# A transformer pair on one core: output projection begun inside the last attention head's scores

## Chip, core and metric

One core of one Trainium2 chip runs the whole program. The metric is device time in microseconds (us); before the change it was 2165.75 us, the median of 3 timed runs. Everything below is about the last 170 us of one execution, and mostly about 50 us in it.

## What is computed

The program runs two transformer blocks one after the other. The part that matters here is the second block's differential attention over 1024 latent rows and 256 context rows, with 8 heads of width 128, and the projection behind it:

```python
s = jnp.einsum('bqhzd,bkhzd->bhzqk', q, k)
p = jax.nn.softmax(s, axis=-1)
a = p[:, :, 0] - lam * p[:, :, 1]
o = jnp.einsum('bhqk,bkhe->bqhe', a, v)
...
of = of * lax.rsqrt(jnp.mean(of * of, axis=-1, keepdims=True) + SUBLN_EPS) * subln_gain * (1.0 - lambda_init)
y = (of * jax.nn.silu(z)) @ w_out
...
rms_norm(x_lat + gt[:, None, :] * y, final_gain)
```

Heads are independent up to `w_out`, which sums over all of them. All products are float32, each done as three products of a high and a low half (hi*hi, lo*hi, hi*lo).

## The kernel before, in words

Each engine has its own hand-written list of instructions, and semaphores order them. `differential_attention` (L2616) holds the lists of all five. A head has two parts, and the same two function names, `scores` and `values`, stand in the list of each engine.

**Scores** is 16 slots, one for each of 8 blocks of 128 queries times 2 maps; even slots are map 0, odd ones map 1. In a slot PE multiplies q by 1280 keys (`score`, L3488: six matmuls) into banks 0 to 2 (map 0) or 3 to 5 (map 1). DVE takes the row maximum (`maxes`, L3231), ACT the exponential with the row sum (`prob`, L3002), and that frees the banks for the score two slots on. When both maps of a block are there, DVE forms two ratios (`ratios`, L3240 and L3242) and the combined weights (`combine`, L3248), and POOL scales them (L2870). DVE's order in block qb is: maximum of map 0, ratios and combination of block qb-1, maximum of map 1. In block 2 DVE also gates the second half of the head before, with two operations on SBUF operands (`gated`, L3260 and L3263).

Between the scores PE has other work: a unit is one of 8 contraction steps of a projection (`contract`, three matmuls, L2609 to L2611). In the last head there is no next head to project for, so its list `z_alone` (L2649) has only the 16 units of z, in bank 6 (first half of the rows) and bank 7 (second half), spread over slots 0 to 9. ACT copies z out after the last unit of each half (`z_copy`, L3008). Slots 10 to 15 hold only scores.

**Values** is 20 steps, 10 tiles of keys for each of 2 halves of the queries. In step n PE turns the weights of tile n+2 with four transposes (`turn`, L3515), through banks 7, 6 and 5 in rotation; ACT copies the turned block out (`hi`, L3040), DVE takes the rest of it (`lo`, L3253), and PE multiplies by v (`times_v`, L3525 to L3528, bank 0 or 3).

**The output projection** has 8 tiles of 128 rows with 8 contraction steps each. One such unit, `out_unit(t, k)`, is six matmuls of 512 columns (L3573) into two banks. It needs the rows k of `w_out` and the output features of head k, each as a high and a low half. Inside the last head they are made beside the rest: ACT rounds weights 0 to 3 (L3072) and features (L3076), POOL subtracts the low halves of these weights and of features 0 to 3 (L2884, L2888, two SBUF operands each), and DVE does the others. `OUT_STEPS` (L2685) puts 11 units of tiles 0 and 1 into the steps of the last head's values; the rest of tiles 0 and 1 and tiles 2 to 7 follow after the loop. `OUT_BANKS` (L2705) gives the banks of tiles 0 to 3 and, in turn, of 4 to 7. `out_wait` (L3547) holds what each unit waits for.

SP loads `w_out` 0 to 3 before the last head's scores, features 0 to 4 once z is finished (its list first stores the second half of the head before, which waits for `gated`), and the others after the last score.

Of the kernel before, what the change touches and what calls it, by code (L numbers as in the profile page):

```python
# [2615 lines left out]
def differential_attention(core, ph, mix_at, lead):  # L2616
# [12 lines left out]
    CONTEXT = 2  # L2629
    TURN_BANK, O_BANK, SS_BANK, VT_BANK = (7, 6, 5), (0, 3), (4, 7), (4, 2, 6)  # L2630
    TURNS = len(TURN_BANK)
    VT = ((0, 4), (4, 4), (8, 2))

# [14 lines left out]
    z_and_v = spread([(p, k, 0.5 if p == 7 else 0.75 if p == 5 else 1.0) for p in range(5, 10) for k in range(KT)], 16)  # L2648
    z_alone = spread([(p, k, 1.0) for p in range(5, 7) for k in range(KT)], 10) + [[] for _ in range(6)]  # L2649
    ended = lambda slots: {n: p for n in range(16) for p, k in slots[n] if k == KT - 1}  # L2650
# [3 lines left out]
    if True:  # L2654
# [29 lines left out]

        OUT_STEPS = {0: (0, 0), 3: (0, 1), 6: (0, 2), 9: (0, 3), 11: (0, 4), 12: (0, 5), 14: (0, 6), 15: (1, 0), 16: (1, 1),  # L2685
                     17: (1, 2), 18: (1, 3)}

        ROW_STEPS, REST_STEPS = {3: 4, 6: 5, 9: 6, 14: 7}, {5: 4, 8: 5, 11: 6}
        FEATURE_STEPS = {0: 2, 2: 3, 4: 4, 7: 5, 9: 6}
        out_hi, out_lo, out_raw = {}, {}, {}  # L2690
# [13 lines left out]

        OUT_BANKS = ((1, 1), (0, 4), (5, 1), (3, 4))  # L2705

# [42 lines left out]
        with nc.Block() as block:  # L2749
# [111 lines left out]
            def _(pool):  # L2861
# [4 lines left out]
                def scores(h, tail, more):  # L2866
                    for qb in range(8):
                        pool.wait_ge(s["comb"], h * 8 + qb + 2)
                        pool.nop(nofuse=True)
                        pool.tensor_scalar(pr[:, qb, :], pr[:, qb, :], rr[:, qb % 2, 0:1], 1.0, ALU.mult, ALU.mult)\  # L2870
                            .then_inc(s["scaled"], 1)
                        if qb == 4 and more:
                            ws.subtract_lo(pool, h + 1, "q")
                        if qb in (2, 3, 4, 5) and not more:
                            out_w_lo(qb - 2)
                        if qb == 6 and not more:
                            feature_lo(0)

# [12 lines left out]
                def values(h, more):  # L2891
                    if not more:
                        for k in range(1, POOL_FEATURES):
                            feature_lo(k)
                        for k in range(ACT_ROWS, KT):
                            out_w_lo(k)
# [39 lines left out]
            def _(act):  # L2936
# [48 lines left out]
                def log_of_mean(h, g):  # L2985
                    act.wait_ge(s["ss_done"], 2 * h + g + 1)
                    act.activation(rt[:, :], ps[SS_BANK[g]][:, :], ACT.Ln, scale=1.0 / P, bias=core.eps[:, 1:2])\
                       .then_inc(s["ln"], 1)
# [46 lines left out]
                def hi(h, n):  # L3035
                    act.wait_ge(s["pt_turned"], STEPS * (h + 1) + n + 1)
                    act.wait_ge(s["pv_done"], STEPS * h + n + 1)
                    if n == 2:
                        act.wait_ge(s["comb"], h * 8 + 9)
                    act.activation(turned_hi(n), ps[TURN_BANK[n % TURNS]][:, :], ACT.Copy).then_inc(s["pt_hi"], 1)  # L3040

                def scores(h, tail, more):
                    pieces = ended(z_and_v if more else z_alone)
                    for slot in range(16):
# [18 lines left out]
                        if slot == 9 and more:  # L3063
                            ws.round_hi(act, h + 1, "q")
                        if slot in (2, 4, 6, 8) and not more:
                            out_w_hi(slot // 2 - 1)
                        if slot in (12, 14) and not more:
                            feature_hi(slot // 2 - 6)

# [122 lines left out]
            def _(dve):  # L3192
# [58 lines left out]
                def lo(h, n):  # L3251
                    dve.wait_ge(s["pt_hi"], STEPS * h + n + 1)
                    dve.tensor_tensor(turned_lo(n), ps[TURN_BANK[n % TURNS]][:, :], turned_hi(n).bitcast(F32),  # L3253
                                      ALU.subtract).then_inc(s["pt_lo"], 1)
# [185 lines left out]
            def _(pe):  # L3440
# [62 lines left out]
                def turn(h, n, more):  # L3503
# [5 lines left out]
                    elif n == 0:  # L3509
                        pe.wait_ge(s["z_copied"], 2 * h + 2)  # L3510
                    if n == 2:
                        pe.wait_ge(s["prob1"], h * 8 + 9)
                    pe.wait_ge(s["pt_lo"], STEPS * h + n + 1)
                    for b in range(4):
                        last = pe.transpose(ps[TURN_BANK[n % TURNS]][:, b * P:(b + 1) * P],  # L3515
                                            pr[:, 4 * g + b, kt * P:(kt + 1) * P], core.ident[:, :])
# [14 lines left out]
                def squares(h, g):  # L3531
                    pe.wait_ge(s["o_copied"], 2 * (2 * h + g) + 3)
                    pe.matmul(ps[SS_BANK[g]][:, :], ones[:, :], rt[:, :], start=True, stop=True)\
                      .then_inc(s["ss_done"], 1)

                def scores(h, tail, more):
                    for slot in range(16):
# [3 lines left out]
                        for p, k in (z_and_v if more else z_alone)[slot]:  # L3541
                            if p < 7:
                                contract(h, p, k, not tail)
                            else:
                                contract_v(h + 1, p - 7, k)

                def out_wait(t, k):  # L3547
# [6 lines left out]
                    if k == 0 and t == 0:  # L3554
                        pe.wait_ge(s["prob0"], 8 * HEADS2 + 1)
                    if k == 0 and t == 1:
# [97 lines left out]
                heads(pe, scores, values)  # L3654
                out_unit(1, 4)
                squares(LAST, 1)
                out_unit(0, 7)
                for k in range(5, KT):
                    out_unit(1, k)
# [126 lines left out]
```

## Time and profile before

| | us |
|---|---|
| timed runs, median (lowest, highest) | 2165.75 (2158.82, 2165.77) |
| the profiled execution's own time | 2162.08 |
| its span, first to last instruction | 2160.3 |
| last head, scores: first score to first turned block | 1993.46 to 2037.02 |
| last head, values: to the last multiplication by v | 2037.02 to 2080.19 |
| projection after the loop, to the end of the span | 2080.19 to 2160.3 |

All times are counted from the start of the span. The profiled execution has 1.8 us outside its span. It is 3.7 us below the median of the three timed runs, which themselves lie 6.95 us apart.

### The profile page before, as it was taken

Reading aid. Unit: us, or ns where it says so; the run is one execution under the profiler, and the core shown is the slowest. Engines: PE = TensorE matmul, PEld = TensorE weight load, DVE = VectorE, ACT = ScalarE, POOL = GpSimd, SP = SyncE. Lnnn points to the kernel's source line nnn. Section 1 sums busy time; section 2 is a strip of 40 time slices with the busy share of each in tenths; the row PEclk is TensorE's granted clock in tenths of the full one; section 3 lists DMA queues with packets and bytes.
Section 4 is the critical chain, followed back from the end, with each engine's and each line's share of the span. In section 5 each row is a group of like instructions: output and inputs, shape, how many; then the busy total and the mean of one; then the engine's idle time right before and its main releaser. Section 6 shows DMA issues by size and latency. Waiting matters only on the chain.

```text
span 2160.3 us, 29344 instructions
## 1 busy us (share of the span) xinstructions
PE 2075.2 (96%) x9996; PEld 1695.4 (78%) x9996; DVE 1399.5 (65%) x1874; ACT 1042.9 (48%) x1677; POOL 762.5 (35%) x503
## 2 busy tenths in 40 slices
PE   6999999979999999999999999999999999999898
PEld 5887877758778888888887877878878888878687
DVE  5545656556587655666445578786868777786863
ACT  4434555554342333332224265666665666666741
POOL 2212232266355545444444532322222222222520
PEclk9999999989999999999999999999999999999899
DMA  3110000024224332236445531101011101102322
GB/s 122 44 40 30 11 29 29 30 86 138 79 98 146 117 117 105 90 117 219 153 144 176 188 124 40 40 30 53 24 44 44 39 29 39 39 32 85 118 79 88
DMA packets 59365, 175.51 MB, mean 81 GB/s; under 512 B 7568, under 2 KB 7984, under 8 KB 59168
## 3 DMA queue, kind: packets, MB, share of 16 engines
q1 hardware_dynamic: 55728, 161.81, 21.8%
q0 software_dynamic: 3568, 12.81, 1.8%
q8 instruction: 40, 0.66, 0.1%
q14 instruction: 29, 0.24, 0.0%
HBM read 144.44 MB, written 29.89 MB: 81 GB/s over the span
## 4 chain that ended last, share of the span: by engine, by line
PE 50%; issue 12%; DVE 9%; ACT 2%; POOL 2%; DMA 1%; SPq 0%; DVEq 0%; POOLq 0%; ACTq 0%
PE psum L1726 16%; PE psum L2473 9%; PE psum L3573 4%; PE psum L1487 3%; PE psum L2609 3%; PE psum L2610 3%; PE psum L2611 3%; PE psum L2549 3%; PE psum L2550 3%; DVE diff_neg_max L3231 2%; DVE diff_probs L3248 1%; POOL diff_rope_sin L2864 1%; POOL w_lo L2596 1%; PE psum L3515 1%; DMA gu_w_next<-in_w_gu 1%
## 5 line engine op out<-in xcount | busy, mean ns | idle before, releaser
L3002 ACT ACTIVATE diff_probs<-psum,diff_neg_max 128x1280 f32<-128x1280 f32 x128 | 170.3, 1330 | 114.4 <-DVE diff_neg_max L3231 113.3
L3231 DVE TENSOR_REDUCE diff_neg_max<-psum 128x1 f32<-128x1280 f32 x128 | 189.3, 1486 | 42.7 <-PE psum L2550 42.5
L2609 PE MATMUL psum<-h_hi,w_hi 128*128 128x512 f32 x480 | 192.0, 400 | 2.9 <-DVE h_lo L1574 2.8
L2610 PE MATMUL psum<-h_lo,w_hi 128*128 128x512 f32 x480 | 189.1, 394 | 0.0
L2611 PE MATMUL psum<-h_hi,w_lo 128*128 128x512 f32 x480 | 188.9, 394 | 0.0
L2870 POOL TENSOR_SCALAR diff_probs<-diff_probs,diff_recip 128x1280 f32<-128x1280 f32 x64 | 85.7, 1339 | 260.2 <-DVE diff_probs L3248 260.2
L2277 DVE TENSOR_TENSOR down_a_lo<-down_feat,down_a_hi 128x512 fp32r<-128x512 f32 x42 | 102.5, 2441 | 114.5 <-ACT down_a_hi L2178 112.5
L395 PE MATMUL psum<-h_hi,w_hi 128*128 128x512 f32 x368 | 152.5, 414 | 9.5 <-POOL w_lo L384 7.5
L1702 POOL TENSOR_TENSOR gu_p_lo<-gu_p_whole,gu_p_hi 128x512 fp32r<-128x512 f32 x84 | 123.2, 1487 | 85.3 <-ACT gu_p_hi L1694 85.3
L2549 PE MATMUL psum<-diff_k_hi_lo,diff_q_hi_twice 128*128 128x512 f32 (+1 forms) x384 | 143.3, 373 | 8.4 <-ACT diff_probs L3002 8.0
L397 PE MATMUL psum<-h_hi,w_lo 128*128 128x512 f32 x368 | 145.1, 394 | 0.0
L396 PE MATMUL psum<-h_lo,w_hi 128*128 128x512 f32 x368 | 145.0, 394 | 0.0
L2034 POOL TENSOR_TENSOR w_lo<-down_w_raw,w_hi 128x1024 fp32r<-128x1024 f32 x40 | 95.8, 2396 | 123.6 <-ACT w_hi L2177 123.6
L384 POOL TENSOR_TENSOR w_lo<-w_whole,w_hi 128x1024 fp32r<-128x1024 f32 x25 | 62.8, 2514 | 213.0 <-ACT w_hi L379 212.7
L1726 PE MATMUL psum<-h_hi,gu_p_hi 128*128 128x512 f32 x336 | 131.4, 391 | 2.7 <-ACT gu_silu_first L1741 2.4
L2550 PE MATMUL psum<-diff_k_hi_lo,diff_q_lo_twice 128*128 128x512 f32 (+1 forms) x384 | 132.8, 361 | 0.0
L1702 POOL TENSOR_TENSOR gu_p_lo<-gu_w_next,gu_p_hi 128x512 fp32r<-128x512 f32 x63 | 91.4, 1456 | 112.4 <-ACT gu_p_hi L1694 112.4
L1726 PE MATMUL psum<-h_lo,gu_p_hi 128*128 128x512 f32 x336 | 130.8, 389 | 0.0
L1726 PE MATMUL psum<-h_hi,gu_p_lo 128*128 128x512 f32 x336 | 130.8, 389 | 0.0
L2596 POOL TENSOR_TENSOR w_lo<-w_whole,w_hi 128x1024 fp32r<-128x1024 f32 x30 | 73.0, 2434 | 162.2 <-ACT w_hi L2591 114.9
L2177 ACT ACTIVATE w_hi<-down_w_raw 128x1024 fp32r<-128x1024 f32 x40 | 42.4, 1061 | 143.1 <-PE psum L2473 132.0
L2609 PEld LDWEIGHTS psum<-h_hi,w_hi 128*128 128x128 f32 x480 | 90.9, 189 | 22.8 <-DVE h_lo L1574 4.2
(452 smaller groups left out, 5654.2 us busy)
## 6 DMA issues: line engine op xcount, KB each, us to landing
down_w_raw<-in_w_down SPq DMA_DIRECT2D x44, 512.0 KB, 3.6
gu_w_next<-in_w_gu SPq DMA_DIRECT2D x42, 512.0 KB, 4.4
w_whole<-in_da_w_in SPq DMA_DIRECT2D x30, 512.0 KB, 3.6
gu_ada_w<-in_ada_w SPq DMA_DIRECT2D x24, 512.0 KB, 3.7
w_whole<-in_w_in SPq DMA_DIRECT2D x23, 512.0 KB, 3.5
kept_hid<-gu_hid SPq DMA_DIRECT2D x44, 256.0 KB, 2.2
down_feat<-kept_hid SPq DMA_DIRECT2D x44, 256.0 KB, 4.2
diff_rope_half<-in_rope SPq DMA_DIRECT2D x17, 512.0 KB, 4.1
```

The source lines that it names most:

```text
L395: pe.matmul(out, wh, rh, start=(k == 0), stop=False)
L397: last = pe.matmul(out, wl, rh, start=False, stop=(k == KT - 1))
L1702: pool.tensor_tensor(self.w_lo[q][:, :], src, self.w_hi[q][:, :].bitcast(F32), ALU.subtract).then_inc(self.s["lo"], 1)
L1726: last = pe.matmul(out, w[:, o], a[:, k, :], start=(q in self.FIRST and k == 0 and m == 0), stop=(k == self.PARTS - 1 and m == 2), skip_gr ...
L2473: last = pe.matmul(core.ps[2 * t + c][:, :], features(g, stop, b)[f][:, t * P:(t + 1) * P], weights(g, first, stop, b)[w][:, c * 512:(c + ...
L2549: pe.matmul(out, self.q_hi[:, z, queries], self.k[:, z, keys], start=True, stop=False)
L2550: return pe.matmul(out, self.q_lo[:, z, queries], self.k[:, z, keys], start=False, stop=True)
L2609: pe.matmul(out, wh, rh, start=(k == 0), stop=False)
L2610: pe.matmul(out, wh, rl, start=False, stop=False)
L2611: last = pe.matmul(out, wl, rh, start=False, stop=(k == KT - 1))
L3002: act.activation(dst, core.psum[:, 1536 * z:1536 * z + NKEY], ACT.Exp, bias=nm[:, qb % 2, z:z + 1], accum_out=rs[:, qb % 2, z:z + 1]).then ...
L3231: dve.tensor_reduce(nm[:, qb % 2, z:z + 1], core.psum[:, 1536 * z:1536 * z + NKEY], AX.X, ALU.max, negate=True).then_inc(s[f"max{z}"], 1)
```

## The change

The z units of the last head are put into slots 0 to 6 (16 units over 7 slots, 3, 2, 2, 3, 2, 2, 2, where before 10 slots held 2, 2, 1, 2, 1, 2, 2, 1, 2, 1). Slots 14 and 15 get one unit each of the output projection's tile 0, which now uses banks 6 and 7, z's, after its copies. The turned blocks of the last head go through banks 1, 2 and 5, which the scores used, and the sums of squares through 4 and 5. Ten units instead of 11 remain in the steps of values, each up to three steps earlier, and four instead of five behind the loop before tile 2. ACT rounds weights 0 to 3 after slots 1, 3, 5, 7 (before: 2, 4, 6, 8) and features 0 to 2 after slots 9, 11, 13 (before: 12 and 14 for two of them, step 0 for the third), and POOL takes the low halves in blocks 1 to 4 and 5 to 7 (before: weights in 2 to 5, one feature in 6, the rest in values).

```diff
+    LAST_TURN_BANK, LAST_SS_BANK = (1, 2, 5), (4, 5)
     TURNS = len(TURN_BANK)
+    is_last = lambda h: isinstance(h, int) and h == HEADS2 - 1
+    turn_bank = lambda h, n: (LAST_TURN_BANK if is_last(h) else TURN_BANK)[n % TURNS]
+    squares_bank = lambda h, g: (LAST_SS_BANK if is_last(h) else SS_BANK)[g]
...
-    z_alone = spread([(p, k, 1.0) for p in range(5, 7) for k in range(KT)], 10) + [[] for _ in range(6)]
+    z_alone = spread([(p, k, 1.0) for p in range(5, 7) for k in range(KT)], 7) + [[] for _ in range(9)]
...
-        OUT_STEPS = {0: (0, 0), 3: (0, 1), 6: (0, 2), 9: (0, 3), 11: (0, 4), 12: (0, 5), 14: (0, 6), 15: (1, 0), 16: (1, 1),
-                     17: (1, 2), 18: (1, 3)}
+        OUT_SLOTS = {14: (0, 0), 15: (0, 1)}
+        OUT_STEPS = {2: (0, 2), 5: (0, 3), 8: (0, 4), 11: (0, 5), 12: (0, 6), 14: (1, 0), 15: (1, 1), 16: (1, 2),
+                     17: (1, 3), 18: (1, 4)}
...
-        FEATURE_STEPS = {0: 2, 2: 3, 4: 4, 7: 5, 9: 6}
+        FEATURE_STEPS = {2: 3, 4: 4, 7: 5, 9: 6}
...
-        OUT_BANKS = ((1, 1), (0, 4), (5, 1), (3, 4))
+        OUT_BANKS = ((6, 1), (0, 4), (1, 1), (3, 2))
...
                        if qb == 4 and more:
                            ws.subtract_lo(pool, h + 1, "q")
-                        if qb in (2, 3, 4, 5) and not more:
-                            out_w_lo(qb - 2)
-                        if qb == 6 and not more:
-                            feature_lo(0)
+                        if qb in (1, 2, 3, 4) and not more:
+                            out_w_lo(qb - 1)
+                        if qb in (5, 6, 7) and not more:
+                            feature_lo(qb - 5)
...
                     if not more:
-                        for k in range(1, POOL_FEATURES):
+                        for k in range(3, POOL_FEATURES):
                             feature_lo(k)
...
                             ws.round_hi(act, h + 1, "q")
-                        if slot in (2, 4, 6, 8) and not more:
-                            out_w_hi(slot // 2 - 1)
-                        if slot in (12, 14) and not more:
-                            feature_hi(slot // 2 - 6)
+                        if slot in (1, 3, 5, 7) and not more:
+                            out_w_hi(slot // 2)
+                        if slot in (9, 11, 13) and not more:
+                            feature_hi(slot // 2 - 4)
...
                         pe.wait_ge(s["v_copied"], 3 * h + 6)
                     elif n == 0:
-                        pe.wait_ge(s["z_copied"], 2 * h + 2)
+                        pe.wait_ge(s["prob0"], h * 8 + 9)
...
                                 contract_v(h + 1, p - 7, k)
+                        if not more and slot in OUT_SLOTS:
+                            out_unit(*OUT_SLOTS[slot])
...
                     if k == 0 and t == 0:
-                        pe.wait_ge(s["prob0"], 8 * HEADS2 + 1)
+                        pe.wait_ge(s["z_copied"], 2 * LAST + 2)
...
                 heads(pe, scores, values)
-                out_unit(1, 4)
+                out_unit(1, 5)
                 squares(LAST, 1)
                 out_unit(0, 7)
-                for k in range(5, KT):
+                for k in range(6, KT):
                     out_unit(1, k)
```

`hi`, `lo`, `turn`, `squares` and `log_of_mean` read `turn_bank(h, n)` and `squares_bank(h, g)` in place of the two tuples.

## Rows read from the trace of the kernel before

**Rows 1.** Page: the span.
```profile
span 2160.3 us, 29344 instructions
```
**Rows 2.** Chain of waits from 2045 on: start, us, what.
```profile
2048.49 1.38 PE psum L3573 x6
...
2082.65 70.78 PE psum L3573 x312
```
**Rows 3.** Stretches: us, busy PE, PEld, DVE, ACT, POOL, granted clock, DMA.
```profile
2023.70:2025.10 1.40, 1.35 (x6) 1.05 (x6) 1.24 (x3) 1.40 (x2) 0.97 (x1) 0.95 1.00 363
...
2028.50:2037.00 8.50, 6.92 (x18) 5.46 (x19) 7.69 (x9) 6.03 (x10) 5.25 (x3) 0.50 0.18 73
...
2040.26:2045.50 5.24, 4.98 (x18) 3.95 (x19) 4.11 (x6) 2.46 (x5) 3.46 (x3) 0.67 0.93 367
2045.50:2081.50 36.00, 36.00 (x189) 29.44 (x188) 24.55 (x27) 22.09 (x34) 16.48 (x9) 1.00 0.09 33
```
**Rows 4.** DVE in order of time: start, us, line, operation, tiles.
```profile
2004.25 2.88 DVE L3231 TENSOR_REDUCE diff_neg_max<-psum 128x1 f32<-128x1280 f32 x2
...
2010.60 0.74 DVE L3260 SCALAR_TENSOR_TENSOR diff_rstd<-diff_o,subg,diff_rstd 128x512 f32<-128x512 f32 x1
2011.37 0.69 DVE L3263 TENSOR_TENSOR diff_rstd<-diff_rstd,diff_silu_z 128x512 f32<-128x512 f32 x1
...
2018.52 0.74 DVE L3242 SCALAR_TENSOR_TENSOR diff_neg_lam_ratio<-diff_recip,neglam,diff_row_sum 128x1 f32<-128x1 f32 x1
...
2037.26 1.49 DVE L3231 TENSOR_REDUCE diff_neg_max<-psum 128x1 f32<-128x1280 f32 x1
...
2041.12 1.55 DVE L3248 SCALAR_TENSOR_TENSOR diff_probs<-diff_probs,diff_neg_lam_ratio,diff_probs 128x1280 f32<-128x1280 f32 x1
2042.59 1.28 DVE L3253 TENSOR_TENSOR diff_pt_lo<-psum,diff_pt_hi 128x512 fp32r<-128x512 f32 x2
```
**Rows 5.** PE in order of time: start, us, line; in brackets idle before, releaser.
```profile
2003.29 0.40 PE L2609 MATMUL psum<-h_hi,w_hi 128*128 128x512 f32 x1
...
2003.98 0.44 PE L2549 MATMUL psum<-diff_k_hi_lo,diff_q_hi_twice 128*128 128x512 f32 x1
...
2034.72 0.80 PE L2549 MATMUL psum<-diff_k_hi_lo,diff_q_hi_twice 128*128 128x512 f32 x1 [0.90 <-ACT diff_probs L3002]
...
2041.17 0.70 PE L3573 MATMUL psum<-w_hi,h_hi 128*128 128x512 f32 x2 [0.26 <-issue]
...
2044.40 1.05 PE L3515 MATMUL psum<-ident,diff_probs 128*128 128x128 f32 x4
...
2046.05 0.60 PE L3515 MATMUL psum<-ident,diff_probs 128*128 128x128 f32 x4
...
2047.19 0.60 PE L3515 MATMUL psum<-ident,diff_probs 128*128 128x128 f32 x4
```
**Rows 6.** POOL in order of time, same columns as PE.
```profile
2009.44 1.34 POOL L2870 TENSOR_SCALAR diff_probs<-diff_probs,diff_recip 128x1280 f32<-128x1280 f32 x1 [3.61 <-DVE diff_probs L3248]
...
2016.86 2.38 POOL L2884 TENSOR_TENSOR w_lo<-w_whole,w_hi 128x1024 fp32r<-128x1024 f32 x1
...
2031.86 1.33 POOL L2870 TENSOR_SCALAR diff_probs<-diff_probs,diff_recip 128x1280 f32<-128x1280 f32 x1 [1.77 <-DVE diff_probs L3248]
2033.16 2.36 POOL L2884 TENSOR_TENSOR diff_out_w_lo<-diff_out_w_whole,diff_out_w_hi 128x1024 fp32r<-128x1024 f32 x1
```
**Rows 7.** An earlier stage: DVE, then POOL in order of time, then L2864's durations (min/median/max).
```profile
1271.71 3.43 DVE L2202 TENSOR_TENSOR hid<-hid,down_ln_f 128x1024 f32<-128x1024 f32 x2
...
1271.89 2.16 POOL L2864 TENSOR_TENSOR diff_rope_sin<-diff_rope_sin,diff_rope_half 128x512 f32<-128x512 f32 x1 [3.11 <-DVE diff_rope_sin L3337]
...
L2864 POOL TENSOR_TENSOR diff_rope_sin<-diff_rope_sin,diff_rope_half x32: 1279/1294/2164, 1271.9 to 1983.2; 128x512 f32<-128x512 f32 x32
```
**Rows 8.** ACT in order of time: one rounding.
```profile
2014.82 1.05 ACT L3072 ACTIVATE diff_out_w_hi<-diff_out_w_whole 128x1024 fp32r<-128x1024 f32 x1
```
**Rows 9.** DMA issues from 1985 to 2090: KB each, median us to landing.
```profile
out_feat_whole<-kept_o_feat SPq DMA_DIRECT2D x7, 512.0 KB, 6.1
```

More of the change, by code:

```diff
@@ L2986, in log_of_mean @@
                     act.wait_ge(s["ss_done"], 2 * h + g + 1)
-                    act.activation(rt[:, :], ps[SS_BANK[g]][:, :], ACT.Ln, scale=1.0 / P, bias=core.eps[:, 1:2])\
+                    act.activation(rt[:, :], ps[squares_bank(h, g)][:, :], ACT.Ln, scale=1.0 / P, bias=core.eps[:, 1:2])\
                        .then_inc(s["ln"], 1)
@@ L3039, in hi @@
                         act.wait_ge(s["comb"], h * 8 + 9)
-                    act.activation(turned_hi(n), ps[TURN_BANK[n % TURNS]][:, :], ACT.Copy).then_inc(s["pt_hi"], 1)
+                    act.activation(turned_hi(n), ps[turn_bank(h, n)][:, :], ACT.Copy).then_inc(s["pt_hi"], 1)
                 def scores(h, tail, more):
@@ L3252, in lo @@
                     dve.wait_ge(s["pt_hi"], STEPS * h + n + 1)
-                    dve.tensor_tensor(turned_lo(n), ps[TURN_BANK[n % TURNS]][:, :], turned_hi(n).bitcast(F32),
+                    dve.tensor_tensor(turned_lo(n), ps[turn_bank(h, n)][:, :], turned_hi(n).bitcast(F32),
                                       ALU.subtract).then_inc(s["pt_lo"], 1)
@@ L3514, in turn @@
                     for b in range(4):
-                        last = pe.transpose(ps[TURN_BANK[n % TURNS]][:, b * P:(b + 1) * P],
+                        last = pe.transpose(ps[turn_bank(h, n)][:, b * P:(b + 1) * P],
                                             pr[:, 4 * g + b, kt * P:(kt + 1) * P], core.ident[:, :])
@@ L3532, in squares @@
                     pe.wait_ge(s["o_copied"], 2 * (2 * h + g) + 3)
-                    pe.matmul(ps[SS_BANK[g]][:, :], ones[:, :], rt[:, :], start=True, stop=True)\
+                    pe.matmul(ps[squares_bank(h, g)][:, :], ones[:, :], rt[:, :], start=True, stop=True)\
                       .then_inc(s["ss_done"], 1)
```

## Prediction

> **What bounds the kernel now.** I read the profile's page first, for the span of 2160.3 us [rows 1], then the chain of waits, which runs through PE's projection from 2082.65 to the end without a break (312 matmuls, 70.78 us) and through PE's steps of values before it [rows 2]. From 2045.5 to 2081.5 PE is busy for all of 36.00 us at full granted clock [rows 3]. So whatever moves the point at which PE becomes dense moves the end by as much, and a unit of the output projection done before that point saves its 1.38 us [rows 2]. Before that point PE is not the limit. In the last head's scores it stands idle once z is done, and its clock is granted at 0.50 (1.2 GHz): from 2028.5 to 2037 three scores, 18 matmuls, take 6.92 us of PE, 2.31 each, where one took 1.35 just before the clock fell [rows 3]. There DVE sets the pace, with its maxima, ratios and combinations. The change puts two units into PE's idle time. The question is what else stands in front of them.
>
> I take the sum on one event, the end of the last combination on DVE. Before, it is 2041.12 + 1.55 = 2042.67 [rows 4]. Behind it come DVE's low half of the first turned block (0.64, half of the 1.28 of two) and the multiplication that reads it.
>
> **Part 1, z in 7 slots.** It adds nothing, it packs. Slots 0 to 3 hold 10 units where they held 7, so three more stand ahead of score 4. A unit is 0.69 (from the unit at 2003.29 to the score at 2003.98), so that score starts at 2003.98 + 2.07 = 2006.05 [rows 5] and is done 1.35 later, 2007.4. Its maximum began at 2004.25 + 1.44 = 2005.69, the second of two back to back [rows 4]. So DVE is **1.6 later** from here on; as it had no idle time to spare, this stays. Ends: 0, if the waits of the first slots hide it, and 2.1, all three units.
>
> **Part 2, POOL's low halves one block earlier.** In block 2 DVE gates the head before with two operations, at 2010.60 and 2011.37, right behind a maximum. POOL had nothing to do then but the end of the scaling (2009.44 to 2010.78), and its first weight came at 2016.86 [rows 4, 6]. Now that weight follows the scaling of block 1 at once, so it falls between the two gate operations. The trace shows what comes of that elsewhere. Two DVE operations of two SBUF operands stand at 1271.71 and a POOL product was ready at 1271.89: POOL's took 2.16 instead of its median 1.29, so it waited for DVE's first, and DVE's second ended only at 1275.14, 1.1 after POOL's [rows 7]. The tiny ratio operation shows it too: 0.74 at 2018.52, ending just as POOL's weight of 2016.86 does (2019.24) [rows 4, 6]. So the second gate operation waits for a whole low half, 2.36 [rows 6]: **2.4 later**. Ends: 0 and 2.4. The end of 0 has one row: the first gate operation of before began 0.18 before POOL's scaling had ended and took its usual 0.74 [rows 4, 6]. I take 2.4, since the rows of two streams on each side are nearest to what will meet here.
>
> The Trainium skill ("SBUF — State Buffer", section "Who interferes with whom") says that a DVE instruction with two SBUF inputs and a GpSimd instruction that reads SBUF exclude each other, and that the second to issue blocks until the first has finished. By that rule the first gate operation of before should have been late as well, by the 0.18 of overlap, and the trace does not show it; the sum would be 2.4 by the rule and 0 by that one row.
>
> The ratio operation of the later blocks meets a low half as before. There are seven of these in the scores now instead of five, but the added first falls beside the gate operations and the added last behind the last ratio, so I cost them at nothing more; if that cover goes, one costs up to 0.7 (the overlap from 2018.52 to 2019.24).
>
> **Part 3, ACT's roundings behind odd slots.** Each is 1.05 [rows 8]. Behind an odd slot it stands ahead of the next exponential of map 0, and the score two slots on waits for that. Four weights and three features do this now. At the high clock a score of 1.35 still comes as DVE wants it; at 1.2 GHz it is 0.96 longer. I take **0**: DVE's waits for slow scores are in the rows of before already. Ends: -1.0 (a score's difference, if the clock stays high) and +1.0.
>
> **Part 4, the two units in slots 14 and 15.** This is the wait that the change adds, and behind it on PE stands the last score. I count from POOL's scaling of block 5, at 2031.86 in before. The low half behind it starts 1.30 later and takes 2.36 [rows 6]; now it is feature 0, which unit (0,0) needs: 3.66. Score 15 could start 2.86 after the same event (2034.72) [rows 5], and DVE took its maximum 5.40 after it (2037.26) [rows 4]. Now PE, in order, waits to 3.7, does the unit, and only then the score. At the high clock that ends at 3.7 + 1.38 + 1.35 = 6.5, **1.1** late; at 1.2 GHz the unit is 1.38 x 2.31 / 1.35 = 2.36 and the end 3.7 + 2.36 + 2.31 = 8.4, **3.0** late. The stretch nearest to it is 2040.26 to 2045.50, with the unit (0,0) of before at 2041.17 in it, and a granted clock of 0.67, a third of the way from 1.2 to 2.4 GHz [rows 3, 5]. So I take 3.0 - 1.9 / 3 = **2.4**. Unit (0,1) then waits for feature 1, one block later, but DVE needs the same time for its last maximum, ratios and combination, so it costs nothing more.
>
> The last combination is thus 1.6 + 2.4 + 0 + 2.4 = 6.4 later, at 2049.1.
>
> **Part 5, values.** The first multiplication by v ends about 0.9 behind the combination (0.64 on DVE, 0.25 on PE), and the next block is turned at 2050.0; before at 2044.40 [rows 5]: +5.6. Before, that step was still at the low clock, 1.65 to 2046.05 where the next is 1.14 [rows 5]: -0.5. From there on one unit less is left: -1.38. The wait for z's copies at the first turn goes, and the one for the last exponential of map 0 that replaces it is over by then. Unit (0,2) in step 2 needs feature 2, whose low half ends 1.30 + 2.36 = 3.7 after the combination [rows 6]; PE is there after 0.9 and two steps of 1.14, 3.2: **+0.5**. Later units follow the old positions of DVE's and POOL's halves by at least a step.
>
> The banks cost nothing: the same matmuls and reads address other numbers, and the last exponentials free 1, 2 and 5 before PE comes. Loads: SP now issues the features when the gate's store is out, about 2016, not 2020; they land in 6.1 [rows 9], 2022, and ACT rounds the first after slot 9, about 2027. That 5 us covers them; without it ACT would stop the exponentials by what is missing. Weights are there since before the scores. Behind the loop the order is unchanged but for the unit that is gone.
>
> **Sum:** 5.6 - 0.5 - 1.4 + 0.5 = **+4.2 us**. Lowest: parts 1, 3, 4 at 1.6 - 1.0 + 1.1 = 1.7 and no collision, which gives 1.7 - 0.8 - 0.5 - 1.4 = -1.0 (0.8 is what values' start had to spare, 6.4 - 5.6). Highest: 2.1 + 2.4 + 1.0 + 3.0 = 8.5, less 0.8, 0.5 and 1.4 and with 0.5 of wait, +6.3, and about 1 more if the first steps of values run at the low clock. The profiled execution took 2162.08; that gives 2166.3. The median of the runs was 3.7 above it, and the four executions shown have 2163.9 as their middle. From that middle I put the forecast at 2168.
>
> **Rivals.** *The fill works.* Nothing is late on DVE, because the waits of the first slots take part 1 up, POOL slips in behind the gate, and features come in time. Then the last combination stays at 2042.67 and two units are out of the way: -0.8 - 0.5 - 1.4 = -2.7, about 2161. For it: PE's idle time is there. Against it: POOL's 3.66 against PE's 2.86 is a matter of order, not of luck. Chance 0.13.
>
> *No collision at the gate.* All else as forecast, +1.9, about 2166. For it, the one row of 0.18 us. Chance 0.22.
>
> *The low clock is carried into values.* PE enters values later and with waits in steps 0 and 2. If these keep it at 1.2 GHz where it was dense for 36.00 us [rows 3], each full stretch costs 2.31 / 1.35 - 1 = 0.71 of it, 25.6 us in all; it decides where more than some 9 us of values run so, +4.2 + 6.6 = 10.8. Then 2175 to 2194, slower. Against it: in before the clock came back within PE's first dense stretch, by 2045.5. Chance 0.05, most of it with a part only.
>
> *It does not do what it says:* units (0,0) and (0,1) begin so late that the time they fill is time that they themselves made. In part this is the forecast; its price is part 4.
>
> **Chances.** The forecast, both parts 2 and 4 as taken, has 0.60. A measurement of this kernel can tell about 0.5%, 10.8 us, from no change; no case but the clock's reaches that, so within it 0.95, slower 0.04; the 0.01 for faster is a gain beyond the filled case, which no row here shows. The range holds the forecast's ends and the two rivals near it, with the executions of before being 7 us apart: 2160 to 2175.
>
> **What would show it.** Right: a second gate operation (L3263) of about 3 us; the first unit of L3573 behind score 14 with POOL L2888 as its releaser, idle 1.5 to 3 us; DVE waiting 1 to 3 us for the last score; the last combination near 2049; ten units in values, dense again from about step 2. Wrong: two gate operations of 1.43 in all, a last combination before 2044, or a unit in slot 14 that finds its feature there.

## The result, and the profile after

The changed kernel took **2170.37 us** (median; 2164.57 to 2175.79), the kernel before in the same series 2164.55 (2158.82 to 2168.71). The ratio is **1.0019, with an interval of 1.0010 to 1.0027**: some 4 us slower (2.2 to 5.8; the two medians lie 5.8 apart, at the upper end of that), which is real, and within the 0.5% that the prediction counted as no change. The profiled execution took 2167.05 us, the one before 2162.08.

The page of after, its span and the busy times of the engines (share, instructions), and below it the busy times on the page of before:

```profile
span 2165.3 us, 29344 instructions
PE 2075.0 (96%) x9996; PEld 1694.1 (78%) x9996; DVE 1400.2 (65%) x1874; ACT 1043.9 (48%) x1677; POOL 763.8 (35%) x503
...
PE 2075.2 (96%) x9996; PEld 1695.4 (78%) x9996; DVE 1399.5 (65%) x1874; ACT 1042.9 (48%) x1677; POOL 762.5 (35%) x503
```

The span is 5.0 longer than in [rows 1] with the same instructions, and no engine is busier by more than 1.3 us. So the time is one of waiting, and only the order of time can tell where. The last head's first score starts at 1993.16 (before: 1993.46), and the change touches nothing ahead of it. I call the time from that score to the end of the span the **stretch**: 166.84 before, 172.14 after, +5.3. It is the measure for single looks below, since an edit of one or two us is lost in the differences between executions. Each such look is one execution. Its last part, from the end of the last multiplication by v on, is the same work in ten of the kernels shown here, after among them, and takes 78.54 to 78.61 in all ten, so at least that part repeats within 0.1. Times "into the stretch" count from that first score.

DVE of after in order of time, the rows that answer to [rows 4]: start, us, line, operation, tiles, count; in brackets the idle time before, and who ended it.

```profile
2006.91 1.49 DVE L3236 TENSOR_REDUCE diff_neg_max<-psum 128x1 f32<-128x1280 f32 x1 [0.93 <-PE psum L2550]
...
2011.63 0.74 DVE L3265 SCALAR_TENSOR_TENSOR diff_rstd<-diff_o,subg,diff_rstd 128x512 f32<-128x512 f32 x1
2012.41 2.78 DVE L3268 TENSOR_TENSOR diff_rstd<-diff_rstd,diff_silu_z 128x512 f32<-128x512 f32 x1
...
2038.92 1.55 DVE L3253 SCALAR_TENSOR_TENSOR diff_probs<-diff_probs,diff_neg_lam_ratio,diff_probs 128x1280 f32<-128x1280 f32 x1
2044.04 1.49 DVE L3236 TENSOR_REDUCE diff_neg_max<-psum 128x1 f32<-128x1280 f32 x1 [3.57 <-PE psum L2550]
...
2047.28 0.22 DVE L3247 SCALAR_TENSOR_TENSOR diff_neg_lam_ratio<-diff_recip,neglam,diff_row_sum 128x1 f32<-128x1 f32 x1
2047.53 1.55 DVE L3253 SCALAR_TENSOR_TENSOR diff_probs<-diff_probs,diff_neg_lam_ratio,diff_probs 128x1280 f32<-128x1280 f32 x1
```

Three delays stand here one behind the other. The maximum of score 4 waits 0.93 for PE and starts 13.75 into the stretch, before 12.23: 1.52. The second gate operation takes 2.78 where it took 0.69 [rows 4]: 2.09. The last maximum waits 3.57 for its score. The last combination ends at 2049.08, 55.92 into the stretch; before it was 49.21.

POOL and PE of after, the same columns:

```profile
2010.48 1.34 POOL L2875 TENSOR_SCALAR diff_probs<-diff_probs,diff_recip 128x1280 f32<-128x1280 f32 x1 [4.38 <-DVE diff_probs L3253]
2011.79 2.86 POOL L2889 TENSOR_TENSOR w_lo<-w_whole,w_hi 128x1024 fp32r<-128x1024 f32 x1
...
2035.22 1.34 POOL L2875 TENSOR_SCALAR diff_probs<-diff_probs,diff_recip 128x1280 f32<-128x1280 f32 x1 [1.77 <-DVE diff_probs L3253]
2036.52 2.35 POOL L2893 TENSOR_TENSOR h_lo<-out_feat_whole,h_hi 128x1024 fp32r<-128x1024 f32 x1
```
```profile
2034.77 0.50 PE L2549 MATMUL psum<-diff_k_hi_lo,diff_q_hi_twice 128*128 128x512 f32 x1 [0.83 <-ACT diff_probs L3007]
...
2038.97 1.19 PE L3580 MATMUL psum<-w_hi,h_hi 128*128 128x512 f32 x2 [2.78 <-issue]
...
2041.67 0.63 PE L2549 MATMUL psum<-diff_k_hi_lo,diff_q_hi_twice 128*128 128x512 f32 x1
...
2050.07 0.60 PE L3520 MATMUL psum<-ident,diff_probs 128*128 128x128 f32 x4
...
2051.21 0.60 PE L3520 MATMUL psum<-ident,diff_probs 128*128 128x128 f32 x4
...
2053.09 0.70 PE L3580 MATMUL psum<-diff_out_w_hi,h_hi 128*128 128x512 f32 x2 [0.60 <-POOL h_lo L2893]
...
2054.55 0.60 PE L3520 MATMUL psum<-ident,diff_probs 128*128 128x128 f32 x4
```

POOL's first weight starts at 2011.79, beside the first gate operation, and takes 2.86 instead of 2.38 [rows 6]. It waits for that operation, and the second gate operation then waits for it, to 2014.65. Unit (0,0) starts at 2038.97, 0.10 after POOL's feature 0 is done (2036.52 + 2.35 = 2038.87). The trace names no releaser ("issue"), but the ends meet. PE had stood idle for 2.78. Then it does the unit, in 2.70 (to 2041.67), and after it the last score. The granted clock shows why both are slow.

Stretches of after: us, busy PE, PEld, DVE, ACT, POOL, granted clock, DMA share, GB/s.

```profile
2030.70:2037.40 6.70, 3.46 (x16) 2.45 (x14) 6.29 (x7) 4.59 (x6) 4.93 (x4) 1.00 0.00 0
2037.60:2044.20 6.60, 5.04 (x12) 3.81 (x12) 2.82 (x5) 2.56 (x5) 4.82 (x3) 0.50 0.00 0
2044.40:2050.00 5.60, 4.05 (x21) 2.96 (x22) 3.99 (x6) 2.99 (x5) 0.74 (x1) 1.00 0.87 315
2050.00:2087.00 37.00, 36.26 (x191) 29.31 (x191) 22.25 (x29) 21.29 (x32) 16.08 (x9) 1.00 0.14 52
```

The clock was up when PE ran out of work at 2036.2, fell in its wait, between 2037.4 and 2037.6, and stayed at 1.2 GHz until the unit and the score were over. From 2044.4 on it is up, and from 2050 values are almost as dense as in [rows 3] (36.26 of 37.00).

### The profile page after: what moved, and what is told of

It is laid out like the page before. It is cut to its first block, busy times and chain, and to the rows that moved or that the text cites. A ratio compares the mean times of both kernels' runs of the same rounds, so it can differ in the third digit from the quotient of the medians.

```text
span 2165.3 us, 29344 instructions
## 1 busy us (share of the span) xinstructions
PE 2075.0 (96%) x9996; PEld 1694.1 (78%) x9996; DVE 1400.2 (65%) x1874; ACT 1043.9 (48%) x1677; POOL 763.8 (35%) x503
## 4 chain that ended last, share of the span: by engine, by line
PE 48%; issue 12%; DVE 10%; POOL 2%; ACT 2%; DMA 1%; SPq 0%; DVEq 0%; POOLq 0%; ACTq 0%
PE psum L1726 15%; PE psum L2473 9%; PE psum L3580 4%; PE psum L2609 3%; PE psum L2610 3%; PE psum L2549 3%; PE psum L2611 3%; PE psum L2550 3%; PE psum L1487 2%; DVE diff_neg_max L3236 2%; DVE diff_probs L3253 1%; POOL diff_rope_sin L2869 1%; DMA gu_w_next<-in_w_gu 1%; POOL w_lo L2596 1%; DMA down_feat<-kept_hid 1%
## 5 line engine op out<-in xcount | busy, mean ns | idle before, releaser
L3236 DVE TENSOR_REDUCE diff_neg_max<-psum 128x1 f32<-128x1280 f32 x128 | 189.5, 1486 | 48.4 <-PE psum L2550 48.3
```

The costliest lines, as they stand in the source:

```text
L3236: dve.tensor_reduce(nm[:, qb % 2, z:z + 1], core.psum[:, 1536 * z:1536 * z + NKEY], AX.X, ALU.max, negate=True).then_inc(s[f"max{z}"], 1)
```

## The experiments

The theory: three places cost, each by itself. They are z's packing, POOL's weight between the gate operations, and unit (0,0) ahead of the last score. The rivals were that two of them are one wait seen twice, that the granted clock is the cause of all of it, and that the fill of slots 14 and 15 pays and only something else is bad. The first three runs take one part of the change back each.

**The gate operations one block earlier**, ahead of POOL's first weight:

```diff
-                        if qb == 2 and tail:
+                        if qb == (2 if more else 1) and tail:
                             gated(h - 1, 1)
```

> The changed kernel, but the last head's gate stands in block 1 on DVE, where POOL has only the scaling. Measured is the stretch from the first score of the last head to the end of the span: 166.8 us before the change (2160.3 - 1993.46), 172.1 with it (2165.3 - 1993.16). Three delays on DVE's path (z packed, collision at the gate, last score behind the first unit): the second gate operation is back at 0.69 and the gate lies half in DVE's wait for score 4, so about 2.1 + 0.9 less: 169.1. The low clock as the cause: the collision is hidden in PE's slow scores, 171.5 to 172.5.

Measured: the second gate operation takes 0.69, the last combination ends at 53.00 into the stretch, and the stretch is 169.20, 2.94 less than after. DVE of this kernel in order of time:

```profile
2008.37 0.74 DVE L3265 SCALAR_TENSOR_TENSOR diff_rstd<-diff_o,subg,diff_rstd 128x512 f32<-128x512 f32 x1
2009.15 0.69 DVE L3268 TENSOR_TENSOR diff_rstd<-diff_rstd,diff_silu_z 128x512 f32<-128x512 f32 x1
...
2043.56 1.49 DVE L3236 TENSOR_REDUCE diff_neg_max<-psum 128x1 f32<-128x1280 f32 x1 [2.88 <-PE psum L2550]
```

The collision goes, with its 2.09, and the wait for the last score is 0.69 shorter too: the granted clock was 0.50 from 44.1 to 47.5 into the stretch only, where after has it to 51.2, so the score ran partly at the high one.

**z in a gentler order**, one unit ahead of score 3 and seven ahead of score 4 in place of ten:

```diff
-    z_alone = spread([(p, k, 1.0) for p in range(5, 7) for k in range(KT)], 7) + [[] for _ in range(9)]
+    z_units = [(p, k) for p in range(5, 7) for k in range(KT)]
+    z_alone = [[z_units.pop(0) for _ in range(n)] for n in (2, 2, 1, 2, 3, 3, 3)] + [[] for _ in range(9)]
```

> The changed kernel, with z's 16 units as 2, 2, 1, 2, 3, 3, 3 over the same seven slots, so that the slots ahead of score 4 hold what they held before. Three delays: DVE's fifth maximum starts 1.2 to 1.6 earlier and all behind it too, stretch 170.5 to 171. The low clock as the cause: z ends as late as with the change, nothing else moves, 172.1.

Measured: the maximum of score 4 is back at 12.23, as before the change, with no wait (it stands in a pair with the one before it); the stretch is 170.19, 1.95 less than after and 0.3 below what was expected. DVE of this kernel:

```profile
2004.30 2.88 DVE L3237 TENSOR_REDUCE diff_neg_max<-psum 128x1 f32<-128x1280 f32 x2
...
2011.42 2.78 DVE L3269 TENSOR_TENSOR diff_rstd<-diff_rstd,diff_silu_z 128x512 f32<-128x512 f32 x1
```

The gate still collides (2.78). So packing and collision are two things. And z in seven slots costs next to nothing if the first four are left as they were: the combination of block 6 ends 46.06 into the stretch, before 43.80, and 2.09 of these 2.26 are the collision.

**The two units out of slots 14 and 15**, into steps 0 and 1 of values:

```diff
-        OUT_SLOTS = {14: (0, 0), 15: (0, 1)}
-        OUT_STEPS = {2: (0, 2), 5: (0, 3), 8: (0, 4), 11: (0, 5), 12: (0, 6), 14: (1, 0), 15: (1, 1), 16: (1, 2),
+        OUT_SLOTS = {}
+        OUT_STEPS = {0: (0, 0), 1: (0, 1), 2: (0, 2), 5: (0, 3), 8: (0, 4), 11: (0, 5), 12: (0, 6), 14: (1, 0), 15: (1, 1), 16: (1, 2),
```

> The changed kernel, with units (0,0) and (0,1) taken out of slots 14 and 15 and put into steps 0 and 1 of values. Three delays: DVE's last maximum no longer waits 3.6 for the last score, the last combination is some 3 earlier, of which one more unit in values takes 1.4 back and the wait for feature 2 in step 2 (0.6) goes: stretch 169.8. If the two units filled idle time: two units later, 172.1 + 2.8 = 174.9. The low clock as the cause: it is as low in slots 7 to 13, 172 or more.

Measured: the last maximum no longer waits, the last combination ends 3.03 earlier (52.89), and the stretch is 169.61, 2.53 less than after. The last maximum of this kernel, with no idle time ahead of it:

```profile
2041.67 1.49 DVE L3236 TENSOR_REDUCE diff_neg_max<-psum 128x1 f32<-128x1280 f32 x1
```

The rival by which the fill pays, 174.9 without it, falls: as the change places them, the two units cost more than they save.

**The clock held up in the scores**, by four matmuls (two products of two) whose result nobody reads behind each score of slots 7 to 13, in z's bank:

```diff
+                        if not more and 7 <= slot <= 13:
+                            if slot == 7:
+                                pe.wait_ge(s["z_copied"], 2 * h + 1)
+                            for _ in range(2):
+                                qk.multiply(pe, ps[6][:, :], 0, slice(0, P), slice(0, HALF))
```

> The changed kernel, with two more products of a key block by queries (four matmuls of 512 columns, 0.92 us, result unused) into z's copied bank 6 behind each score of slots 7 to 13, to keep PE's clock up. Three delays: the granted clock stays near 1.0 and DVE's waits for slow scores go (0.7 + 0.8 + 0.3), but the collision and the wait of unit (0,0) for POOL stay, with the unit and the last score in 2.7 instead of 5.1: stretch 168.5 to 169.5. The low clock as the cause: all of the 5.3 goes, 167 or below.

Measured: 171.98, no gain; **my expectation missed by 2.5**. Stretches and DVE of this kernel:

```profile
2021.40:2038.20 16.80, 13.16 (x59) 9.58 (x58) 16.16 (x17) 11.35 (x18) 11.42 (x7) 1.00 0.29 119
2038.50:2045.00 6.50, 5.39 (x13) 4.18 (x14) 2.90 (x3) 1.85 (x3) 4.22 (x3) 0.50 0.00 0
```
```profile
2024.22 2.88 DVE L3236 TENSOR_REDUCE diff_neg_max<-psum 128x1 f32<-128x1280 f32 x2
...
2027.44 0.74 DVE L3247 SCALAR_TENSOR_TENSOR diff_neg_lam_ratio<-diff_recip,neglam,diff_row_sum 128x1 f32<-128x1 f32 x1
...
2044.23 1.49 DVE L3236 TENSOR_REDUCE diff_neg_max<-psum 128x1 f32<-128x1280 f32 x1 [3.57 <-PE psum L2550]
```

The clock was up from 2021.4 to 2038.2, and the waits of 0.76 and 0.34 that after has for the slow scores of slots 10 and 12 are gone (the maxima stand in pairs). But the tiny ratio operation behind them then came earlier and met POOL's product again: 0.74 at this place and in the next block, where after has 0.22 and 0.52. What the scores gave, the ratios took. And the clock fell all the same in PE's wait for unit (0,0). So the low clock in the middle of the scores is not the cause of the loss, and raising it there does not help. What it costs at the unit is measured with the last kernel.

**The collision alone.** The kernel before, with nothing changed but POOL's weights, one block earlier:

```diff
-                        if qb in (2, 3, 4, 5) and not more:
-                            out_w_lo(qb - 2)
+                        if qb in (1, 2, 3, 4) and not more:
+                            out_w_lo(qb - 1)
```

> The kernel before, with one part of the change alone: POOL takes the low halves of weights 0 to 3 in blocks 1 to 4 instead of 2 to 5. Collision at the gate: the second gate operation takes 2.8 instead of 0.69, and the stretch from the first score of the last head to the end of the span goes from 166.8 us to 168.5 to 169. No collision, or one that other waits hide: 166.3 to 167.

Measured: stretch 168.15, 1.31 more than before, which is between the two expectations and 0.35 short of the one with a collision; last combination 1.59 later. DVE of this kernel:

```profile
2010.49 0.75 DVE L3260 SCALAR_TENSOR_TENSOR diff_rstd<-diff_o,subg,diff_rstd 128x512 f32<-128x512 f32 x1
2011.27 2.77 DVE L3263 TENSOR_TENSOR diff_rstd<-diff_rstd,diff_silu_z 128x512 f32<-128x512 f32 x1
```

The one edit makes the whole of the collision, 2.77 against 0.69, so the rival by which nothing collides falls. Some 0.5 of it came back before the last combination and 0.3 behind it.

**A kernel that avoids all three.** The gentler z; the gate operations in block 0; everything that POOL makes one block earlier, so that feature 0 is there when slot 14's unit wants it; ACT's roundings behind even slots:

```diff
-                        if qb in (1, 2, 3, 4) and not more:
-                            out_w_lo(qb - 1)
-                        if qb in (5, 6, 7) and not more:
-                            feature_lo(qb - 5)
+                        if qb in (0, 1, 2, 3) and not more:
+                            out_w_lo(qb)
+                        if qb in (4, 5, 6) and not more:
+                            feature_lo(qb - 4)
...
-                        if slot in (1, 3, 5, 7) and not more:
-                            out_w_hi(slot // 2)
-                        if slot in (9, 11, 13) and not more:
-                            feature_hi(slot // 2 - 4)
+                        if slot in (2, 4, 6, 8) and not more:
+                            out_w_hi(slot // 2 - 1)
+                        if slot in (10, 12, 14) and not more:
+                            feature_hi(slot // 2 - 5)
...
-                        if qb == 2 and tail:
+                        if qb == (2 if more else 0) and tail:
```

> The changed kernel without its three delays: z's units as 2, 2, 1, 2, 3, 3, 3; the last head's gate in block 0, beside DVE's wait for score 2; ACT rounds weights after slots 2, 4, 6, 8 and features 0 to 2 after 10, 12, 14; POOL takes weights in blocks 0 to 3 and features in 4 to 6, so that unit (0,0) finds feature 0 in slot 14. Three delays as the whole cause: the last combination is back near where it was before the change (49.2 us behind the first score), and two units are done ahead of values: stretch 164 to 165.5, time 0.1% below the kernel before. If something else in the change costs (banks, the turned blocks' wait for the last exponential of map 0, the low clock): 167 or more.

Measured: ratio to before 0.9989 (0.9977 to 1.0001), stretch 167.16. The last combination ends at 49.48, as expected, but the stretch missed what was expected of it by about 2. PE and stretches of this kernel:

```profile
2030.43 0.63 PE L3581 MATMUL psum<-w_hi,h_hi 128*128 128x512 f32 x2
...
2034.21 0.62 PE L3581 MATMUL psum<-diff_out_w_hi,h_hi 128*128 128x512 f32 x2
...
2038.40 0.65 PE L3521 MATMUL psum<-ident,diff_probs 128*128 128x128 f32 x4 [1.78 <-ACT diff_probs L3008]
...
2041.58 0.79 PE L3534 MATMUL psum<-diff_pt_lo,diff_v_hi 128*128 128x512 f32 x1 [1.91 <-DVE diff_pt_lo L3259]
```
```profile
2026.20:2039.70 13.50, 9.17 (x44) 6.76 (x44) 11.60 (x13) 9.78 (x14) 9.57 (x5) 1.00 0.30 109
2039.90:2046.50 6.60, 4.92 (x16) 4.05 (x17) 3.99 (x6) 2.30 (x4) 1.33 (x1) 0.50 0.42 166
2046.70:2083.00 36.30, 36.17 (x185) 29.02 (x185) 20.04 (x26) 21.98 (x33) 13.14 (x7) 1.00 0.12 44
```

Both units now run without a wait. But with them out of the way nothing stands in the next gaps of PE, and it waits 1.78 for the last exponential and 1.91 for the first low half, right ahead of its dense part, with 1.3 us of matmuls between the two waits. The clock fell as the second of them began, at 2039.7 to 2039.9, and the first 4.9 us of values ran at 1.2 GHz. Two theories were left for the 2 us: the clock, or the two waits alone. The next two kernels fill the gaps, one with useless work and one with useful work.

**Useless work in the two waits.** Eight matmuls behind slot 15 and eight in step 0, into bank 0, whose result nobody reads:

```diff
+                    if not more:
+                        pe.wait_ge(s["prob0"], h * 8 + 9)
+                        for c in range(8):
+                            pe.matmul(ps[0][:, :], core.hh[:, 0, 0:P], out_hi[0][:, 0:HALF], start=(c == 0), stop=(c == 7))
...
+                        if not more and n == 0:
+                            for c in range(8):
+                                pe.matmul(ps[0][:, :], core.hh[:, 0, 0:P], out_hi[0][:, 0:HALF], start=(c == 0), stop=(c == 7))
```

> The kernel of x6_best, with repeats of unit (0,0)'s first product (eight matmuls each, 1.8 us, result unused) in PE's two waits, behind slot 15 and in step 0 of values. If what x6_best lost is PE's clock, which was low for 6.8 us from the end of these waits: the granted clock stays at 1.0, and 4.9 us of steps at 1.2 GHz become 2.8: stretch 165.1. If it is something else in values: 167.2 or more.

(The clock of the sixth kernel was low from the start of the second wait, and not from the end of the waits, as this expectation has it.)

Measured: stretch 164.85, 2.31 less, though PE does 16 matmuls more and the last combination ends where it did (49.49). The multiplication that waits for DVE's first low half starts 50.14 into the stretch in both kernels, and PE has only 0.25 of idle time before it. The time that was at 0.50, from 48.5 to 55.1 into the stretch, is 2044.3 to 2050.9 here, and now at 1.00. PE and stretches of this kernel:

```profile
2045.99 0.50 PE L3534 MATMUL psum<-diff_pt_lo,diff_v_hi 128*128 128x512 f32 x1 [0.25 <-DVE diff_pt_lo L3259]
```
```profile
2040.20:2046.50 6.30, 6.05 (x33) 4.68 (x32) 4.69 (x7) 2.99 (x5) 4.52 (x3) 1.00 0.98 387
2046.50:2080.00 33.50, 33.38 (x179) 27.21 (x178) 22.18 (x29) 21.02 (x31) 13.49 (x8) 1.00 0.04 10
```

That names the clock: the waits end when they did, and the work behind them is quicker.

**Useful work in the second wait**, unit (0,2) in step 0 and not in step 2:

```diff
-        OUT_STEPS = {2: (0, 2), 5: (0, 3), 8: (0, 4), 11: (0, 5), 12: (0, 6), 14: (1, 0), 15: (1, 1), 16: (1, 2),
+        OUT_STEPS = {0: (0, 2), 5: (0, 3), 8: (0, 4), 11: (0, 5), 12: (0, 6), 14: (1, 0), 15: (1, 1), 16: (1, 2),
```

> The kernel of x6_best, with unit (0,2) in step 0 of values instead of step 2, where PE stood idle for 1.9 us until DVE's low half of the first turned block. One unit more is done in a wait: the stretch from the first score of the last head to the end of the span falls by 1.4 from 167.2 us, and by up to 2.0 more if PE's clock stays up for it: 163.8 to 165.8. If unit (0,2) only pushes the first multiplication by v back: 167.2.

Measured: stretch 165.38, ratio 0.9994 (0.9985 to 1.0004). That is 1.78 less than the sixth kernel: the unit uses the second wait. But nothing stands in the first, and the clock is still low from 48.3 to 51.7 into the stretch.

**Both**: the unit in step 0 and the eight useless matmuls behind slot 15.

> The kernel of x7_step0 with x8_warm's eight matmuls behind slot 15 (result unused): both waits are filled and the clock stays up, stretch 163 to 164, time 0.1 to 0.2% below the kernel before. If the clock is not the cause of x6_best's loss: as x7_step0.

Measured: **ratio 0.9983 (0.9971 to 0.9996)**, 2161.0 us where before took 2165.14; stretch 164.11, 2.73 less than before. It beats the kernel before, though only by 0.17%, and with it the change. Its interval overlaps that of the kernel with the unit alone, so between these two only the stretch tells. Its stretches:

```profile
2025.20:2037.00 11.80, 9.21 (x43) 7.09 (x42) 11.18 (x11) 7.80 (x11) 8.25 (x6) 1.00 0.13 48
2037.20:2041.70 4.50, 4.04 (x22) 2.91 (x21) 3.37 (x5) 2.54 (x5) 2.73 (x2) 1.00 0.93 356
2041.70:2078.00 36.30, 35.83 (x188) 28.59 (x186) 23.74 (x29) 21.89 (x34) 13.72 (x8) 1.00 0.11 42
```

The clock is never down from 2025.2 to the end of values, the gaps of PE hold two units and a third in step 0, and the last combination is 0.27 later than before.

**What the low clock costs in part 4.** The fourth kernel, with twelve more useless matmuls (six products of two) between score 14 and unit (0,0), to keep the clock up through the wait:

```diff
+                        if not more and slot == 14:
+                            for _ in range(6):
+                                qk.multiply(pe, ps[6][:, :], 0, slice(0, P), slice(0, HALF))
```

> The kernel of x4_clock, with six more of its products (2.8 us, result unused) between the score of slot 14 and unit (0,0), so that PE's clock does not fall in that wait. Three delays, the last of which depends on the clock: unit and last score take 2.7 instead of 5.1, DVE's wait for the last score falls from 3.6 to 1.1 to 1.4, the last combination comes about 1.8 earlier, stretch 169.5 to 170.5. If the wait does not hang on the clock: 172.

Measured: the clock is at 1.00 through unit (0,0) and score 15. A stretch, DVE and PE of this kernel:

```profile
2019.00:2045.00 26.00, 20.80 (x90) 15.27 (x90) 23.68 (x22) 16.02 (x24) 17.55 (x10) 1.00 0.34 123
```
```profile
2043.35 1.49 DVE L3236 TENSOR_REDUCE diff_neg_max<-psum 128x1 f32<-128x1280 f32 x1 [1.30 <-PE psum L2550]
```
```profile
2046.00 1.03 PE L3588 MATMUL psum<-diff_out_w_hi,h_hi 128*128 128x512 f32 x2 [2.69 <-POOL h_lo L2893]
```

DVE waits 1.30 instead of 3.57, so 2.27 of the wait was the clock. The last combination ends at 53.57, 2.28 earlier than in the fourth kernel. The stretch, 170.89, is only 1.09 shorter and just above what was expected. Unit (0,1) now waits 2.69 for feature 1, the clock falls there, the first turned block comes late behind it, and DVE waits 1.88 for ACT's copy of it. That unit waited only 0.45 in after, because the last score was late ahead of it. So with the clock up through all the scores from 2019 on the stretch is still 4.05 longer than before: the rival by which the clock is the cause of all of it falls.

## Why the prediction was right, step by step

The sum was +4.2, the stretch shows +5.3 and the series about +4: right in mechanism and sign, with one term too small. That the sum comes out so near to the series is in part luck. Part 4 was 0.8 too small and parts 1 to 3 together 0.5 too large, and the series is known only to 2.2 to 5.8.

- **Part 1**, 1.6: measured 1.52, and the second kernel takes it back. The prediction's own times give 1.71 (2007.40 less 2005.69), not 1.6; score 4 started 1.89 later in the stretch, where three units were put at 2.07.
- **Part 2**, 2.4: measured 2.09. The choice between the rows of two streams on each side and the one row of 0.18 us was right. POOL's product is 2.86 because it waited 0.49 for the first gate operation, and the second gate operation could begin only behind it. By the rule of the Trainium skill ("SBUF — State Buffer", "Who interferes with whom") the sum was 2.4. The trace agrees that the one waits for the other's end, at a cost of 2.09: POOL's product ends at 2014.65, and the gate operation only 0.54 behind it. The row of 0.18 did not decide here, and after has it again (POOL's scaling ends at 2011.82, the first gate operation starts at 2011.63 and takes its 0.74). Why that pair does not exclude each other stays open. The rival "no collision" (chance 0.22) falls.
- **Part 3**, 0: about -0.1. The combination of block 6 ends 3.51 later, parts 1 and 2 are 3.61. DVE waits somewhat longer for slow scores (1.82 in slots 8 to 12 of after, 1.05 in slots 12 and 14 of before), and the ratios lose less to POOL in return (1.65 in blocks 3 to 6, before 2.08). Counted from start to start the waits cost 0.6 more and the ratios give 0.4 back; another 0.3 comes back in short gaps, 0.2 of it ahead of the gate operations.
- **Part 4**, 2.4: measured **3.2**, and this is the term that was mis-sized. From the end of block 6's combination to the end of the last one it is 5.41 before and 8.61 after. The rows of before that stand against those of after above:

```profile
2035.71 1.55 DVE L3248 SCALAR_TENSOR_TENSOR diff_probs<-diff_probs,diff_neg_lam_ratio,diff_probs 128x1280 f32<-128x1280 f32 x1
...
2040.49 0.60 DVE L3242 SCALAR_TENSOR_TENSOR diff_neg_lam_ratio<-diff_recip,neglam,diff_row_sum 128x1 f32<-128x1 f32 x1
```

  DVE waits 3.57 for the last score, where the signs of a right forecast had 1 to 3, and the last ratio operation, at 0.22 instead of 0.60, gives 0.38 back. The prediction took a clock between the levels, 0.67, from the nearest stretch [rows 3]. The unit and the score ran at 0.50 throughout, the end that it had put at 3.0, and the unit took 2.70 where 2.36 was its price there. The last kernel shows the other end: with the clock up, 2.3 of this is gone and 0.9 is left, where the prediction had 1.1 (its own terms, 3.7 + 1.38 + 1.35 - 5.40, give 1.0). Its count of POOL's 3.66 against PE's 2.86 holds; in after the unit starts 3.75 after the scaling does (2035.22 to 2038.97).
- **Part 5**: the next turned block is 5.97 later in the stretch (50.94 before, 56.91 after), where 5.6 was predicted, because the last combination is 6.7 later and not 6.4. Its step takes 1.14 (2050.07 to 2051.21), the -0.5 is there; the wait for feature 2 is 0.60, 0.5 was predicted. One sentence failed: "Later units follow the old positions of DVE's and POOL's halves by at least a step." Unit (0,6), now in step 12, waits some 0.3 for its feature's low half from DVE. (Units (0,2) and (0,3) moved forward by four steps, not by up to three, as the section on the change has it.) Counted from start to start the two waits cost more, since the unit behind a wait is slower too: a step with a unit in it takes 1.13 + 1.38 = 2.51 elsewhere, from 2051.21 to 2054.55 it takes 3.34, and from 2069.73 to 2072.63 it takes 2.90. That is 0.83 and 0.39, and 5.97 - 0.51 - 1.38 + 0.83 + 0.39 = 5.3 is the whole difference. The 1.1 that the sum lacks is thus 0.4 in the turned block, 0.3 in the wait for feature 2, and 0.4 in the wait of unit (0,6), which it put at nothing.

Chain of after around that unit: start, us, what.

```profile
2068.27 0.69 DVE diff_pt_lo L3258
2068.96 2.07 DVE h_lo L3307
2071.16 1.63 PE psum L3580 x6
```

DVE's low half ends at 2071.03 and the unit starts at 2071.16; PE was there at 2070.86, so the end of the values now hangs on DVE for a moment.

**The rivals.** The clock carried into values (0.05) did not happen in after, where it is at 1.00 from 2044.4. But it is no empty threat: in the sixth kernel it happened for 4.9 us, at a price of 2.3. "The fill works" put -2.7 on a kernel with nothing late and two units out of the way. The sixth kernel is nearest to that, and with the clock low it has +0.32; with the clock held up by useless work in both waits it has -1.99. The ninth's -2.73 has a third unit in a wait as well, so that the two numbers meet is luck. The idle time can be used, then, but not by these two units alone; and the forecast was right about why the change as made does not get it. "It does not do what it says" holds for these units as the change places them: without them in the slots the stretch is 2.53 shorter.

Taken back one at a time, the three parts are worth 2.94, 1.95 and 2.53, more in sum than the 5.3 lost. The costs of after stand against gains (a unit less in values, a first step at the high clock) that these kernels keep, and two of the single edits also shorten the low clock ahead of the last score.

## What to carry to other kernels

Work that is put into an idle slot of an in-order engine starts when its last input is there, and what stands behind it in the order starts later still: count the producer's chain from the event that both share (here 3.66 on POOL against 2.86 on PE) before calling the slot free. Before moving a two-operand operation on POOL, look which two-operand operations of DVE it then falls between. And the idle time just ahead of PE's dense stretch decided here at which clock that stretch began (sixth kernel, and the one with useless work in its waits): fill such time with real work where there is some.

## What the runs showed of the hardware

- In the sixth kernel the granted clock fell as PE's wait of 1.91 us began, behind a wait of 1.78 and 1.3 us of matmuls, and in after 1.2 to 1.4 us into the wait of 2.78. Both times it was at 1.2 GHz for the 6.6 us of the stretch shown. Sixteen useless matmuls in the sixth kernel's two waits kept it at 2.4 GHz and made the stretch 2.3 us shorter.
- A POOL product that was ready while DVE ran the first of two two-operand operations went in between in all six kernels in which the order allowed it; the second DVE operation took 2.77 or 2.78 each time.
- A higher clock gave nothing while DVE set the pace: in the fourth kernel (171.98 against 172.14 us) scores came earlier, and the ratio operation of 0.22 then met POOL's product and took 0.74.
